# Forgetting attention: the 16-query chunks of both heads of a pair as one step of 48 rows

## The diff under test

The 16-row chunks of the two heads become one step: head 0 in rows 0 to 15, head 1 in rows 32 to 47 of the same PSUM banks, and all that follows works on 48 rows. The pair has nine steps, the seven projection products of each half are put behind them in new groups and in the order 5, 4 for 4, 5. `weigh` is called by chunk, the output of chunk 3 comes in the last step of the pair, and the sigmoid of the gate follows the second exponential of a pair, not the first.

```
-        STEPS = [(ch, hh) for ch in range(len(CH)) for hh in range(2)]
+        STEPS = [(ch, hh) for ch in range(4) for hh in range(2)] + [(4, 0)]
...
-        FX_ORDER = (1, 2, 6, 7, 4, 5, 3)
+        FX_ORDER = (1, 2, 6, 7, 5, 4, 3)
...
-        FX_PIECES = (((0, 1), (0, 2)), ((0, 6),), ((0, 7),), ((0, 4), (0, 5)), ((0, 3), (1, 1)), ((1, 2), (1, 6)), ((1, 7),),
-                     ((1, 4), (1, 5)), ((1, 3),), ("turn",))
+        FX_PIECES = (((0, 1), (0, 2)), ((0, 6),), ((0, 7), (0, 5)), ((0, 4), (0, 3)), ((1, 1), (1, 2)), ((1, 6),),
+                     ((1, 7), (1, 5)), ((1, 4), (1, 3)), ("turn",))
...
-            return i, n, ch, hh, qs, qn, qs + qn
+            return i, n, ch, hh, qs, P if ch < 4 else 48, qs + qn
...
-                for a, b in [(0, min(ke, 512))] + ([(512, ke)] if ke > 512 else []):
-                    da = max(a, qs)
-                    mm = nc.tensor.matmul(PSF[0:qn, base + a:base + b], fx_q[i % 2][:, hh, qs:ke], fx_k[i % 2][:, hh, a:b], start=True, stop=(da >= b))
-                    if da < b:
-                        mm = nc.tensor.matmul(PSF[0:qn, base + da:base + b], MASK_ID[0:qn, 0:qn], MASK_ADD[0:qn, da - qs:b - qs],
+                if ch < 4:
+                    nc.tensor.matmul(PSF[:, base:base + ke], fx_q[i % 2][:, hh, qs:ke], fx_k[i % 2][:, hh, 0:ke], start=True, stop=False)
+                    mm = nc.tensor.matmul(PSF[:, base + qs:base + ke], MASK_ID[:, :], MASK_ADD[:, :], start=False, stop=True)
+                else:
+                    rows = lambda hh: slice(32 * hh, 32 * hh + META)
+                    for a, b in ((0, SEQ), (SEQ, T1)):
+                        for hh in range(2):
+                            nc.tensor.matmul(PSF[rows(hh), base + a:base + b], fx_q[i % 2][:, hh, qs:ke], fx_k[i % 2][:, hh, a:b],
+                                             start=True, stop=(b == SEQ))
+                    for hh in range(2):
+                        mm = nc.tensor.matmul(PSF[rows(hh), base + SEQ:base + T1], MASK_ID[0:META, 0:META], MASK_ADD[0:META, 0:META],
                                               start=False, stop=True)
                 mm.then_inc(S("fx_s"), 1)
...
-                    at = P * kb if kb < 4 else 16
+                    at = P * kb if kb < 4 else 64
                     mm = nc.tensor.transpose(PS[0:kn, m % 2, at:at + qn], fx_p[0:qn, m % 2, ks:ks + kn], ID[0:qn, 0:qn])
...
-                if m > 0 and m % 2 == 0:
-                    weigh(m - 2)
+                if m > 0 and m % NS % 2 == 0:
+                    weigh(5 * (m // NS) + m % NS // 2 - 1)
...
-                if n == 0:
+                if n == 1:
                     gate(i)
...
+                at = 2 * ((5 * i + ch) % 2) + hh
...
-                v.tensor_copy(fx_ptb[0:META, m % 4, 4, 0:META], PS[0:META, m % 2, 16:32])
-                v.tensor_copy(fx_ptb[:, m % 4, 0:4, 0:META], PS[:, m % 2, :].rearrange("p (a b) -> p a b", b=P)[:, :, 0:META]).then_inc(S("fx_pt"), 1)
+                v.tensor_copy(fx_ptb[0:META, at:at + 2, 4, 0:META], PS[0:META, m % 2, 64:P].rearrange("p (h c) -> p h c", h=2)[:, :, 0:META])
+                whole = PS[:, m % 2, :].rearrange("p (a b) -> p a b", b=P)[:, :, 0:64].rearrange("p a (h c) -> p h a c", h=2)
+                v.tensor_copy(fx_ptb[:, at:at + 2, 0:4, 0:META], whole[:, :, :, 0:META]).then_inc(S("fx_pt"), 1)
...
+                if n == NS - 1:
+                    output(i, 3)
```

More of the change, by code:

```diff
@@ L450, in turn, with weigh @@
                     ks, kn = CH[kb]
-                    at = P * kb if kb < 4 else 16
+                    at = P * kb if kb < 4 else 64
                     mm = nc.tensor.transpose(PS[0:kn, m % 2, at:at + qn], fx_p[0:qn, m % 2, ks:ks + kn], ID[0:qn, 0:qn])
                 mm.then_inc(S("fx_tr"), 1)
[L455 to L459, removed]
-                if n == 0:
+            def weigh(f):
+                i, ch = divmod(f, 5)
+                halves, qn = (slice(0, 64), slice(64, 128)), CH[ch][1]
+                pe.wait_ge(S("fx_pt"), NS * i + min(2 * ch + 2, NS))
+                if ch == 0:
                     pe.wait_ge(fx_values, i + 1)
-                if 5 * i + ch >= 2:
-                    pe.wait_ge(S("fx_out"), 5 * i + ch)
+                if f >= 2:
+                    pe.wait_ge(S("fx_out"), f)
                 apart(pe)
@@ L467, in weigh @@
                     for hh in range(2):
-                        mm = nc.tensor.matmul(PS[halves[hh], 2 + (5 * i + ch) % 2, 0:qn], fx_v[i % 2][0:kn, kb, halves[hh]],
-                                              fx_ptb[0:kn, (m + hh) % 4, kb, 0:qn], start=(kb == 0), stop=(kb == ch))
+                        mm = nc.tensor.matmul(PS[halves[hh], 2 + f % 2, 0:qn], fx_v[i % 2][0:kn, kb, halves[hh]],
+                                              fx_ptb[0:kn, 2 * (f % 2) + hh, kb, 0:qn], start=(kb == 0), stop=(kb == ch))
                         if kb == ch:
@@ L488, in fox_pe @@
                     piece(m // NS + 1, m % NS)
-            weigh(FX_STEPS - 2)
+            weigh(5 * KD - 1)
             pe.wait_ge(S("fx_out"), 5 * KD + 1)
@@ L606, in fox_dve @@
             dve.wait_ge(S("fx_ln"), 1)
-            piece(0, 3)
+            piece(0, 2)
             c(v.scalar_tensor_tensor(out=x, in0=x, scalar=0.0, in1=ab, op0=ALU.min, op1=ALU.subtract))
@@ L635, in turned @@
                 dve.wait_ge(S("fx_tr"), m + 1)
+                at = 2 * ((5 * i + ch) % 2) + hh
                 if ch < 4:
-                    v.tensor_copy(fx_ptb[:, m % 4, 0:ch + 1, :], PS[:, m % 2, 0:P * (ch + 1)].rearrange("p (a b) -> p a b", b=P)).then_inc(S("fx_pt"), 1)
+                    v.tensor_copy(fx_ptb[:, at, 0:ch + 1, :], PS[:, m % 2, 0:P * (ch + 1)].rearrange("p (a b) -> p a b", b=P)).then_inc(S("fx_pt"), 1)
                     return
-                v.tensor_copy(fx_ptb[0:META, m % 4, 4, 0:META], PS[0:META, m % 2, 16:32])
-                v.tensor_copy(fx_ptb[:, m % 4, 0:4, 0:META], PS[:, m % 2, :].rearrange("p (a b) -> p a b", b=P)[:, :, 0:META]).then_inc(S("fx_pt"), 1)
+                v.tensor_copy(fx_ptb[0:META, at:at + 2, 4, 0:META], PS[0:META, m % 2, 64:P].rearrange("p (h c) -> p h c", h=2)[:, :, 0:META])
+                whole = PS[:, m % 2, :].rearrange("p (a b) -> p a b", b=P)[:, :, 0:64].rearrange("p a (h c) -> p h a c", h=2)
+                v.tensor_copy(fx_ptb[:, at:at + 2, 0:4, 0:META], whole[:, :, :, 0:META]).then_inc(S("fx_pt"), 1)
             def output(i, ch):
                 qs, qn = CH[ch]
-                dve.wait_ge(S("fx_pv"), NS * i + 2 * ch + 2)
+                dve.wait_ge(S("fx_pv"), 10 * i + 2 * ch + 2)
                 if ch == 0:
@@ L649, in fox_dve @@
             gates(0)
-            for n in range(4, NS):
+            for n in range(3, NS):
                 piece(0, n)
```

## What the kernel has to compute

```
def forgetting_attention(q, k, v, c):
    ...
    for q0 in range(0, lp, Q_BLOCK):
        end = q0 + Q_BLOCK
        s = jnp.einsum('bhqd,bhkd->bhqk', q[:, :, q0:end], k[:, :, :end]).astype(jnp.float32) * scale
        s = s + c[:, :, q0:end, None] - c[:, :, None, :end]
        mask = jnp.arange(end)[None, :] <= jnp.arange(q0, end)[:, None]
        s = jnp.where(mask, s, -jnp.inf)
        p = jax.nn.softmax(s, axis=-1).astype(v.dtype)
        outs.append(jnp.einsum('bhqk,bhkd->bhqd', p, v[:, :, :end]))
    return jnp.concatenate(outs, axis=2)

def fox_mixer(x, w_in, w_out, k, v, c):
    qg = x @ w_in
    q = to_heads_padded(qg[..., :D_MODEL], k.shape[2])
    o = forgetting_attention(q, k, v, c)[:, :, :length]
    ...
    return (o * jax.nn.sigmoid(qg[..., D_MODEL:])) @ w_out
```

## Where the time went without the edit

| | |
|---|---|
| median of three runs | 3578.29 us (3576.45 to 3578.46) |
| profiled execution, its own time | 3577.0 us |
| span of its profile | 3575.2 us |
| TensorE busy over the span | 3413.7 us (95%) |
| VectorE busy | 1698.7 us (48%) |
| ScalarE busy | 1032.9 us (29%) |
| GpSimd busy | 1076.9 us (30%) |
| attention stage, scores of the first to values of the last pair | 822.3 to 1142.2 us |

### One profiled run, no edit

The page is one execution under the profiler, slowest core; times in us unless marked ns, Lnnn a source line. Parts: engine busy times, 40 slices in busy tenths (PEclk is TensorE's granted clock), DMA queues, the critical chain, the costliest instruction groups (busy, mean ns, idle before and its releaser), DMA issues.

```text
span 3575.2 us, 51026 instructions
## 1 busy us (share of the span) xinstructions
PE 3413.7 (95%) x16678; PEld 2786.6 (78%) x16678; DVE 1698.7 (48%) x2872; ACT 1032.9 (29%) x2069; POOL 1076.9 (30%) x876
## 2 busy tenths in 40 slices
PE   9998999979999899998999999899999999899997
PEld 7887888866776788887446787788888778788886
DVE  3354546454555445644445544345553433355544
ACT  3432332122332223212316333123321324223311
POOL 0023444432221335441000333334544100344542
PEclk9999999999999999997999999989999899989998
DMA  3222222211110122221210111112222111122221
GB/s 114 76 82 89 76 88 77 88 65 48 54 54 30 65 86 84 88 77 47 66 47 19 65 53 53 60 64 77 93 88 94 48 60 54 59 71 76 94 89 71
DMA packets 68617, 249.29 MB, mean 70 GB/s; under 512 B 7520, under 2 KB 7520, under 8 KB 68496
## 3 DMA queue, kind: packets, MB, share of 16 engines
q1 hardware_dynamic: 68496, 247.72, 20.2%
HBM read 245.59 MB, written 2.10 MB: 69 GB/s over the span
## 4 chain that ended last, share of the span: by engine, by line
PE 86%; issue 5%; DVE 5%; ACT 2%; POOL 1%; DMA 1%; DVEq 0%; POOLq 0%; ACTq 0%; SPq 0%
PE psum L1909 51%; PE psum L1844 11%; PE psum L404 6%; PE psum L1854 4%; PE psum L1942 2%; PE psum L437 1%; PE psum L2000 1%; PE psum L1962 1%; PE psum L1268 1%; PE psum L468 1%; DMA w_ring<-units 1%; PE psum L452 1%; PE psum L892 1%; DVE stream L2284 0%; ACT scratch L986 0%
## 5 line engine op out<-in xcount | busy, mean ns | idle before, releaser
L1909 PE MATMUL psum<-scratch 128*128 128x256 f32 (+1 forms) x3600 | 814.9, 383 | 3.2 <-ACT scratch L2055 3.0
L1909 PEld LDWEIGHTS psum<-scratch 128*128 128x128 f32 x3600 | 683.3, 190 | 110.2 <-ACT scratch L2055 5.5
L2504 POOL TENSOR_TENSOR scratch<-w_ring 128x512 f32<-128x512 f32 (+2 forms) x160 | 202.8, 1268 | 1653.3 <-DMA w_ring<-units 924.3
L2055 ACT ACTIVATE scratch<-psum 128x264 f32<-128x264 f32 (+1 forms) x480 | 184.8, 386 | 909.3 <-PE psum L1909 864.3
L2356 DVE TENSOR_TENSOR scratch<-scratch,psum 128x264 f32<-128x264 f32 (+1 forms) x264 | 108.5, 425 | 503.3 <-PE psum L1909 475.4
L1909 PE MATMUL psum<-scratch,w_ring 128*128 128x256 f32 (+1 forms) x1200 | 275.6, 382 | 0.0
L1909 PE MATMUL psum<-acts,w_ring 128*128 128x264 f32 (+1 forms) x1088 | 252.8, 391 | 3.8 <-ACT acts L1699 1.1
L1909 PEld LDWEIGHTS psum<-scratch,w_ring 128*128 128x128 f32 x1200 | 227.9, 190 | 34.9
L1909 PEld LDWEIGHTS psum<-acts,w_ring 128*128 128x128 f32 x1088 | 211.8, 195 | 38.9 <-issue 5.1
L2509 POOL TENSOR_TENSOR scratch<-w_ring 128x512 f32<-128x512 f32 (+2 forms) x160 | 224.9, 1406 | 0.0
L2512 POOL TENSOR_TENSOR scratch<-w_ring,scratch 128x512 f32<-128x512 f32 (+2 forms) x160 | 223.6, 1397 | 2.6 <-PE psum L1909 2.4
(11 more groups left out here) (414 smaller groups left out, 4978.9 us busy)
## 6 DMA issues: line engine op xcount, KB each, us to landing
w_ring<-units SPq DMA_DIRECT2D x463, 512.0 KB, 3.5
residual<-x_t SPq DMA_DIRECT2D x4, 528.0 KB, 5.8
out_t<-residual SPq DMA_DIRECT2D x1, 2048.0 KB, 7.1
params<-cols SPq DMA_DIRECT2D x1, 568.5 KB, 7.8
gate_w_sb<-gate_w SPq DMA_DIRECT2D x1, 96.0 KB, 10.0
```

The lines of the kernel that those rows point to most:

```text
L1909: mm = nc.tensor.matmul(out, weights(k), moving(k), start=(p in (1, 2, 5) and k == 0), stop=(k == h - 1), skip_group_check=(p != 2))
L2055: nc.scalar.activation(kept(q, n, H), quad_bank(q, p, H), ACT.Copy).then_inc(q_copied, 1)
L2504: g.tensor_tensor(s(1), row(1, 0), row(1, 1), ALU.add).then_inc(q_weight, 1)
```

## Timing with the edit

New time over old: 0.9957, so close to no change.

| | before | after |
|---|---|---|
| median | 3578.29 us (3573.5 to 3581.02, 9 runs) | 3562.14 us (3556.59 to 3569.41, 9 runs) |
| ratio | | 0.9957, 95% interval 0.9948 to 0.9966 |
| profiled execution, its own time | 3577.0 us | 3556.59 us |
| span of its profile | 3575.2 us | 3554.9 us |
| TensorE busy | 3413.7 us | 3389.1 us |

The account below looks back on a forecast made before the run. TensorE was taken to bound the seven pairs carrying products, latency the last pair. Savings of 8 us in the seven and 2.4 us in the last sum to 10.4 us of 3578.3, giving 3568 us, range 3563 to 3573.

Parts of the forecast that it names:

- The new spread: Projection products in their new places: only moved, each still behind a step or product after its needed copy; counted as nothing.
- The joint step in the seven pairs: Pairs carrying products for the next: TensorE needs 1.9 us for 2.94, saving 1.1 us a pair, 8 us in seven.
- the joint scores at 1.5 us: Joint 16-row step on TensorE: three long passes, 1.3 us, and about 0.2 us for short ones and masks.
- a little: Seam around the removed 16-row step in each of seven pairs: a small saving, given no size of its own.
- The rival, a late sigmoid that idles TensorE: Gate's sigmoid later on ScalarE delays product 6's copy, idling TensorE 2 us a pair; about 3584 us; slower 0.05.
- The last pair, 2.4 us: Last pair, without products, runs on latency: the second 16-row step's 2.86 us lag goes, less 0.4 us; 2.4 us saved.
- The 0.4 us taken off for longer scores: Last pair: joint scores expected to take longer, lowering the saving from 2.86 to 2.4 us.

## Review

### Why the prediction was wrong in its size

Forecast were 3568 us, 3563 to 3573, by a sum of 10.4 us saved; measured were 3562.14 us, 16.2 us saved. The direction was right, the time lies just below the range. The main cause of the outcome is the joint step: TensorE bounds the seven pairs that carry the next pair's projection products, and the step of 16 rows that goes was work of TensorE. With the joint step and the old order of products the attention stage was 12.8 us shorter and the kernel took 3560.42 us for 3578.31. The second cause is the order of the products at the start of the stage, ahead of the first pair's scores: that order alone gave 6.0 us in the stage, 4.7 of it in the start, and the kernel took 3569.21 us. Set against the sum, the start gave 5.0 us where nothing was counted, the seven pairs 7.2 for 8, and the last pair 2.8 for 2.4.

**The new spread counted as nothing.** This is the step that failed. Each half of a pair's projections has seven products, and the change puts product 5 ahead of product 4. The forecast counted nothing for it, since each product still has a step or a product between it and the copy that it needs. That looked at the pairs only. At the start of the stage the products run with no steps between them, and there the old order had product 4 right behind product 7: it waited 2.36 us for the copy of 7, and product 3 waited 1.11 us for the sum of 5. With 5 ahead of 4 the start fell from 52.8 to 47.8 us (48.1 with the order alone). Inside the later pairs the order alone changed nothing (41.36 us a pair). The new grouping did, together with the joint step: with it a later pair took 40.46 us, with the old order and grouping 39.77, since the new one turns the values 2.6 us sooner, while ScalarE is still busy with the sigmoid. The trace of the kernel before showed that there was something to gain at the start: from 780 to 822 us TensorE was busy for 28.60 of 42 us.

**The joint step in the seven pairs, 1.1 us each.** The size measured, 1.03 us, is close by luck, as a balance of two errors. It is also an average, of 3.5 us in the first pair and 0.90 in each undisturbed later one, less a slowed one. With the gate's sigmoid moved behind the copy of the values, the changed kernel takes 38.91 us a pair, where the kernel before takes 41.36: the change without its late sigmoid is worth 2.45 us a pair, and since the order of the products alone left these pairs at 41.36, it comes from the joint step and what goes with it. Of this 1.09 us is the scores, 2.20 for two steps less 1.11: the forecast let head 1's first pass overlap only head 0's second and put the joint scores at 1.5 us, but they took 1.11 us, as long as one head's. The page "TensorE: Matmul & The Clock Gate" of the Trainium skill says, in "Part 3: Packing small matmuls — row/col tiling", that matmuls which use different 32x32 tiles of the array run at the same time, and that for tiles side by side in columns the output partitions pick the tile. The traces agree, with eight passes in 1.08 us, to rows 0 to 15 and 32 to 47, for four in 1.07. The transposes give 0.3 us (0.37 us twice, then 0.42 once). The other 1.0 us is waits and seams around the second small step, and it was put at "a little": 0.45 us of it is at the first transposes of a pair, which start 1.00 us behind the turning of the values before (950.87 to 951.87) and 0.55 with the sigmoid moved (935.37 to 935.92). The rest was not taken apart.

**The rival, a late sigmoid that idles TensorE.** It was named as the way to a slower kernel, with about 2 us a pair, and slower had a chance of 0.05. It came about, behind another wait than the one named: the first of the projection products in a pair waited 1.37 us for the copy of the turned values, not product 6 for the copy that it needs. It cost 40.46 less 38.91, 1.55 us in each of six pairs, plus 1.6 us in the one pair where the two products behind the wait ran at half the clock, and so took back more than half of the 2.45 us without turning the sign. The 3584 us named with it need 2 us in all eight pairs; the first has no such copy and the last no such product. The page "ScalarE: Activation LUTs", "What ACT_TABLE_LOAD costs", of the Trainium skill puts a table load at about 1283 ns and a drain of about 1380 ns with it; here the load takes 1.28 us. It starts 0.02 us behind the end of the last record of the exponential (898.58 and 0.19), and the sigmoid starts 0.02 us behind the end of the load (898.79 and 1.28 to 900.09). So the traces agree on the load and show no such drain; by the rows a switch costs 1.3 us here. Two loads and the sigmoid are 3.2 us of ScalarE, of which the load ahead and the sigmoid, 1.9 us, stand ahead of the copy.

**The last pair, 2.4 us.** It measured 2.78 us. The mechanism was right: the second 16-row step waited for the exponential of the first and started 2.86 us behind it, and that went with the step. Up to the small scores the pair took 17.6 us in both kernels; from there to the output projection it went from 9.13 us (1133.94 to 1143.07) to 6.31 (1119.42 to 1125.73). The 0.4 us taken off for longer scores did not come, since the joint scores took no longer.

**The whole.** The stage gave 15.0 us in the first profile of the changed kernel and 14.4 in a second; the measured 16.2 us has an interval of 12 to 19. The range ended at 15.3 us saved, which was too narrow for a forecast with no term for the start of the stage.

### What to carry to other kernels

Where small steps leave most of the array's columns unused, put them in separate 32-row groups of the output: the second one's scores were free here, and with TensorE busy all the time a pair got 2.45 us shorter for one small step less, of which only 1.4 us were its scores and transposes and the rest waits and seams around it. When a change moves an operation on an engine off the critical path (here a sigmoid between two table loads), list what stands behind it in that engine's queue, and who waits for that: putting it behind the copy that TensorE waited for made the kernel 13 us faster at the medians, 8.8 us of it shown in the stage. Read the start of a stage by itself; an order that costs nothing between other work can stall where that work is missing.

### What the runs showed of the hardware

Scores of two heads with 16 rows each, written to rows 0 to 15 and 32 to 47, took 1.08 us for eight passes, against 1.07 us for four of one head, although the program issues the long matmul of one head ahead of the other's. A wait of 1.45 us on TensorE was followed by some 3.3 us at half the clock, 1.2 GHz, in all six rounds of one kernel (5.35 to 5.49 us for 3.80), while a wait of 1.37 us in the changed kernel was followed by it in one round of six (5.44 us), in two separate runs at the same place. So the price of such a gap can be twice its length, and whether it is paid changes from round to round.
